# Seven-product feed-forwards: first roundings, low splits and the factor's columns in another order

## The chip, the cores and the metric

The kernel runs on one core of one Trainium2 chip. The metric is the device time of one execution in microseconds (us), as the median of several runs. The engines are TensorE (PE, its weight loads apart as PEld), VectorE (DVE), ScalarE (ACT), GpSimd (POOL) and SyncE (SP), which issues the loads of the weights.

## What is computed

The reference is a two-part transformer over 512 tokens of width 1024: a block with attention, a gated linear recurrence and two modulated feed-forwards, then a second block whose four feed-forwards are `x = x + 0.5 * swiglu(...)`. The change touches three of those four (`ffn1` and `ffn2` of layer 0, `ffn2` of layer 1):

```python
x = x + 0.5 * swiglu(rmsnorm_2(x, ffn1_norm[layer]), ffn1_w_gate[layer], ffn1_w_up[layer], ffn1_w_down[layer])
```

with a hidden width of 2816, all in float32.

## The kernel before

**Numbers and splits.** Every matrix operand is split in two: a high part, rounded by ScalarE to the matmul's reduced format (`split_hi`, L423 for weights), and a low part, the remainder, made by VectorE (`split_lo`, L436). A product of two split operands is three matmuls (high by high, high by low, low by high; L1742 to L1744 in the seven-product networks, L837 to L839 elsewhere). Weights are split in one fixed order of chunks for the whole kernel; ScalarE and VectorE each go through it in order, a few chunks ahead of TensorE.

**The seven-product networks** (`seven_ffn`, three of them, from 1936.9, 2449.8 and 3484.4 us) compute gate and value of a feed-forward in 11 units, each with seven smaller products instead of eight, as in Strassen's method. The products of a unit are A11, S1, S2, A12, S3, S4, A22. The four A are weights as loaded; S1 to S4 are sums and differences of weights that VectorE makes (`Stream.sum`, L451, L455, L459, L463). S2 needs S1; S3 and S4 need S2; each sum must be rounded by ScalarE and then split low by VectorE before TensorE may use it. One product is 24 matmuls of 256 columns. Units 0, 1, 2 run one after the other, then down projections (L837 to L839) and single units alternate, and units 9 and 10 again follow each other.

ScalarE keeps three partial results of a unit (`act_keep`, L1771), and applies two silus (`act_silu`, L1776): half 1 at the fifth product, half 0 at the seventh. VectorE adds and multiplies (`dve_even`, L1821 to L1841); its last step of a unit, L1841, needs the silu of half 0, and stands ahead of the sum S3 and the low split of S2 of the next unit.

**The junction.** The input of a network is normalised late: its blocks are made from the sums of the work before while that is still giving its eight outputs (`BlockFeed`, called for output m). For each pair p of outputs ScalarE scales (L1177) and rounds blocks (L1166); VectorE makes four differences (L1203, L1210 to L1213), the blocks' low parts (L1195), and adds squares (L1248, `dve_add`). The normalising factor itself comes later: TensorE sums the squares into columns (`pe_columns`, L1260), ScalarE takes the root (`act_root`, L1266, with a load of its function table where another one is active), VectorE inverts and makes a diagonal (`dve_diagonal`, L1271, L1273), TensorE spreads it (`pe_spread`, L1281), ScalarE copies it (`act_rstd`, L1286), and VectorE multiplies by it from the fifth product on (L1821, L1823). The residuals of the work before are L1499 and L1981.

Each engine works through its instructions in the order in which the code writes them, with waits on semaphores; nothing reorders them. All programs below are one such order for each engine.

Of the kernel before, what the change touches and what calls it, by code (L numbers as in the profile page):

```python
# [863 lines left out]
class Gather:  # L864
# [25 lines left out]
    def act(self, m, free=()):  # L890
        k = self.k
        for t in free:
            k.act.wait_ge(t)
        for si in range(self.ns):
            k.act.wait_ge(self.finished(m, si))
            if m > 1:
                k.act.wait_ge(self.added(m - 1 if si else m - 2, si))
            k.A.activation(self.slots[si][m % 2] if m else self.ACC[si], self.x[si][:, m, :], ACT.Square)\
                .then_inc(self.sem[0], 1)
        if m == 6:  # L900
            k.A.activation(k.SM[:, 103:104], k.eps(EPS), ACT.Sqrt).then_inc(self.sem[2], 1)
# [214 lines left out]
class BlockFeed:  # L1116
# [51 lines left out]
    def act(self, m, free=()):  # L1168
        k, (p, odd) = self.k, divmod(m, 2)
        for t in free:  # L1170
            k.act.wait_ge(t)
        if m > 5:
            k.stream.split_hi(self.first + m - 6)
        k.act.wait_ge(self.finished(m, 0))
        k.act.wait_ge(self.at("beside", 4 * p))
        k.act.wait_ge(self.low(p - 1, 1 if odd else 0))
        k.A.activation(self.Y[:, self.O if odd else self.E], k.X[:, m, :], ACT.Copy, scale=self.gain(m))\  # L1177
            .then_inc(self.sem["scaled"], 1)
        if odd and m < 7:
            self.act_hi(p, 1)  # L1180
            self.act_square(m)
        elif odd:
            self.act_hi(p, 2)
            self.act_hi(p, 1)
            self.act_square(m)
        else:
            if p:
                self.act_hi(p - 1, 2)
            self.act_hi(p, 0)
            self.act_square(m)  # L1190

    def dve_lo(self, p, part):
# [22 lines left out]
    def dve(self, m, free=()):  # L1215
        k, st, (p, odd) = self.k, self.k.stream, divmod(m, 2)
        for t in free:
            k.dve.wait_ge(t)
        if m == 7:
            self.dve_add(6)  # L1220
            st.split_lo(self.first + 1)
            self.dve_t234(p)
            st.sum(self.up, 0, "S2")
            self.dve_lo(p, 2)
            self.dve_lo(p, 1)
        elif odd:
            self.dve_add(m - 1)
            self.dve_t234(p)
            self.dve_lo(p, 1)
        else:  # L1230
            if m:
                self.dve_add(m - 1)
            if m == 6:
                st.sum(self.up, 0, "S1")
            self.dve_t1(p)
            if m == 6:
                st.split_lo(self.first)
            self.dve_lo(p, 0)
            if p:
                self.dve_lo(p - 1, 2)  # L1240

    def dve_add(self, m):
        k = self.k
# [442 lines left out]
def seven_ffn(k, up, down, following=None):  # L1686
# [3 lines left out]
    st, source = k.stream, k.feed  # L1690
# [8 lines left out]
    with ExitStack() as scope:  # L1699
# [16 lines left out]
        def pe_unit(u, c):  # L1716
            for q in range(7):
                w = st.operand(c + q, up, (u, PARTS[q]), 8)
                if q == 0:
                    x_bank[u], before = k.banks.take(ev.at(9 * u + 8))  # L1720
                elif q == 1:
                    y_bank[u], before = k.banks.take(ev.at(9 * u + 6))
                elif q == 3:
                    z_bank[u], before = k.banks.take(ev.at(9 * u + 1))
                elif q == 2:
                    before = sn.at(3 * u + 1)
                elif q == 4:
                    before = sn.at(3 * u + 3)
                elif q == 5:
                    before = sn.at(3 * u + 2)  # L1730
                else:
                    before = ev.at(9 * u + 3)
                k.pe.wait_ge(before)
                bank = (x_bank, y_bank, x_bank, z_bank, x_bank, y_bank, x_bank)[q][u]
                for f in range(2):
                    out = bank[:, 256 * f:256 * f + 256]
                    for p in range(4):
                        if u == 0:
                            k.pe.wait_ge(source.ready(p, blocks[q]))
                        bh, bl = (t[:, p, 256 * blocks[q]:256 * blocks[q] + 256] for t in (source.blocks.hi, source.blocks.lo))  # L1740
                        wh, wl = w.k(4 * f + p)
                        k.T.matmul(out, wh, bh, start=(q in (0, 1, 3) and f == 0 and p == 0), stop=False, skip_group_check=True)  # L1742
                        k.T.matmul(out, wh, bl, start=False, stop=False, skip_group_check=True)  # L1743
                        ins = k.T.matmul(out, wl, bh, start=False, stop=(p == 3), skip_group_check=True)  # L1744
                ins.then_inc(pd.sem, 1)
                st.used[c + q] = pd.at(7 * u + q + 1)
                if u == 0 and q == 1:
                    source.pe_columns()
                if u == 0 and q == 2:
                    source.pe_spread()  # L1750

        def pe_program():
# [13 lines left out]
        def act_keep(u, q):  # L1766

            src, slot = ((x_bank, 1), (y_bank, 2), (x_bank, 0))[q]
            k.act.wait_ge(hl.at(u - 1))
            k.act.wait_ge(pd.at(7 * u + q + 1))  # L1770
            k.A.activation(UT[:, u % 2, slot, :], src[u], ACT.Copy).then_inc(sn.sem, 1)  # L1771

        def act_silu(u, h):
            a = UT[:, u % 2, h, :]
            k.act.wait_ge(ev.at(9 * u + (2 if h else 7)))
            k.A.activation(a, a, ACT.Silu).then_inc(si_.sem, 1)  # L1776
# [7 lines left out]
        def act_program():  # L1784
            for t in arena:
                k.act.wait_ge(t)
            left = None
            for kind, j, m, d, c in steps:
                if kind == "up":
                    for q in range(7):  # L1790
                        if j == 0 and q == 2:
                            source.act_root()
                        st.split_hi(st.look(c + q))
                        if j == 0 and q == 3:
                            source.act_rstd()
                        if q < 3:
                            act_keep(j, q)
                        if q == 0 and left is not None:
                            act_hidden(left)
                        if q == 4:  # L1800
                            act_silu(j, 1)
                        if q == 6:
                            act_silu(j, 0)
                    left = j
                else:
                    st.split_hi(st.look(c))
                    if left is not None:
                        act_hidden(left)
                        left = None
                    if feed and j == 4 and m:  # L1810
                        feed.act(m - 1, [pd.at(7 * n_units)])
            if feed:
                feed.act(7)
# [41 lines left out]
        def dve_program():  # L1855
# [3 lines left out]
            for n, (kind, j, m, d, c) in enumerate(steps):  # L1859
                after = steps[n + 1][0:2] if n + 1 < len(steps) else None  # L1860
                if kind == "up":
                    for q in range(7):
                        if owed is not None:
                            dve_residual(*owed)
                            owed = None
                        if q == 1 and low is not None:
                            dve_hidden(low)
                            low = None
                        if q == 0 and left is not None:
                            dve_even(left, 7)  # L1870
                            left, low = None, left
                        if j == 0 and q == 4:
                            k.dve.wait_ge(source.rstd())
                        if q > 3:
                            dve_even(j, q)
                        if j == 0 and q == 0:
                            source.dve_add(7)
                        if q == 0:
                            st.split_lo(c + 1)
                            st.sum(up, j, "S3")  # L1880
                        if q == 1:
                            st.split_lo(c + 3)
                            st.sum(up, j, "S4")
                        if j == 0 and q == 2:
                            source.dve_diagonal()
                        st.split_lo(c + q + 2)
                        if after[0] == "up" and q == 5:
                            st.sum(up, after[1], "S1")
                        if after[0] == "up" and q == 6:
                            st.sum(up, after[1], "S2")  # L1890
# [2603 lines left out]
```

## Time and profile before

| | us |
|---|---|
| median of 3 runs | 3825.49 |
| lowest and highest run | 3821.24, 3825.62 |
| the profiled execution | 3836.61 |
| its span | 3835.3 |

| engine | busy us | share of the span |
|---|---|---|
| TensorE matmuls | 3706.9 | 97% |
| TensorE weight loads | 3118.8 | 81% |
| VectorE | 2354.2 | 61% |
| ScalarE | 1527.1 | 40% |
| GpSimd | 268.6 | 7% |

TensorE is the engine to look at; what the others do matters where it waits for them. A row of the timeline gives the start, the duration, the engine, the line and operation, and in brackets how long the engine stood idle before it and what released it. A VectorE or ScalarE instruction may start a little before the row ahead of it has ended.

### The profile page before, as it was taken

How to read it: one execution, taken by the hardware profiler on the slowest of the kernel's cores; microseconds unless marked ns; L12 is line 12 of the kernel's file. 1: busy time of each engine (PE TensorE's matmuls, PEld its weight loads, DVE VectorE, ACT ScalarE, POOL GpSimd, SP SyncE). 2: the span in 40 equal slices, each digit the busy share in tenths (PEclk: the TensorE clock that was granted, in tenths of full speed). 3: DMA queues.
4: the chain of work that ended last, by engine and by line, in shares of the span. 5: the costliest groups of instructions: out<-in, count | busy, mean ns of one | idle time of the engine just before them, and what ended most of it. 6: DMA issues, size and time to landing. Idle time of an engine off the chain costs nothing.

```text
span 3835.3 us, 50958 instructions
## 1 busy us (share of the span) xinstructions
PE 3706.9 (97%) x20580; PEld 3118.8 (81%) x20580; DVE 2354.2 (61%) x3602; ACT 1527.1 (40%) x2446; POOL 268.6 (7%) x209
## 2 busy tenths in 40 slices
PE   7999999999999998999999999999999999969999
PEld 4868778888888866788889986899977888748998
DVE  5446566765556446544488877888743444488886
ACT  3245443323234424323354445544432222475443
POOL 0000001860000010000000011000020000200000
PEclk8899999999999989999999999999999999999999
DMA  5200012333322201222233322333322222202332
GB/s 211 96 28 1 1 39 83 132 132 121 131 90 69 72 23 33 83 99 98 89 102 102 105 94 78 93 105 99 105 79 86 94 99 88 78 12 87 107 109 89
DMA packets 233146, 330.38 MB, mean 86 GB/s; under 512 B 14417, under 2 KB 151249, under 8 KB 232913
## 3 DMA queue, kind: packets, MB, share of 16 engines
q1 hardware_dynamic: 230320, 320.40, 25.4%
q10 hardware_dynamic: 2592, 6.74, 0.5%
q8 instruction: 163, 2.67, 0.3%
q14 instruction: 71, 0.57, 0.1%
HBM read 324.99 MB, written 2.10 MB: 85 GB/s over the span
## 4 chain that ended last, share of the span: by engine, by line
PE 85%; DVE 5%; ACT 2%; issue 1%; POOL 0%; ACTq 0%; DVEq 0%
PE ps L837 17%; PE ps L839 17%; PE ps L838 17%; PE ps L1742 5%; PE ps L1744 5%; PE ps L1743 5%; PE ps L2141 2%; PE ps L2126 1%; PE ps L2116 1%; PE ps L2117 1%; PE ps L2021 1%; PE ps L2022 1%; PE ps L2023 1%; DVE t L436 1%; PE ps L3234 1%
## 5 line engine op out<-in xcount | busy, mean ns | idle before, releaser
L837 PE MATMUL ps<-t 128*128 128x512 f32 (+1 forms) x2620 | 958.3, 366 | 4.3 <-DVE t L3636 2.7
L838 PE MATMUL ps<-t 128*128 128x512 f32 (+1 forms) x2620 | 951.3, 363 | 0.0
L839 PE MATMUL ps<-t 128*128 128x512 f32 (+1 forms) x2620 | 950.3, 363 | 0.0
L436 DVE TENSOR_TENSOR t<-t 128x1024 fp32r<-128x1024 f32 (+2 forms) x454 | 536.8, 1184 | 299.3 <-ACT t L423 296.3
L423 ACT ACTIVATE t<-t 128x1024 fp32r<-128x1024 f32 (+2 forms) x454 | 458.4, 1010 | 635.4 <-PE ps L839 419.7
L837 PEld LDWEIGHTS ps<-t 128*128 128x128 f32 x2620 | 499.5, 191 | 87.4 <-issue 6.7
L838 PEld LDWEIGHTS ps<-t 128*128 128x128 f32 x2620 | 499.4, 191 | 76.9 <-issue 1.9
L839 PEld LDWEIGHTS ps<-t 128*128 128x128 f32 x2620 | 498.9, 190 | 77.4
L1742 PE MATMUL ps<-blocks_hi,t 128*128 128x256 f32 x1392 | 393.6, 283 | 17.0 <-DVE t L436 16.6
L1743 PE MATMUL ps<-blocks_lo,t 128*128 128x256 f32 x1392 | 390.9, 281 | 0.0
L1744 PE MATMUL ps<-blocks_hi,t 128*128 128x256 f32 x1392 | 390.8, 281 | 0.0
L1742 PEld LDWEIGHTS ps<-blocks_hi,t 128*128 128x128 f32 x1392 | 263.8, 190 | 20.2 <-DVE t L436 18.9
L837 PE MATMUL ps<-tail_hi,t 128*128 128x512 f32 x672 | 270.4, 402 | 8.1 <-DVE t L436 8.1
L839 PE MATMUL ps<-tail_hi,t 128*128 128x512 f32 x672 | 264.5, 394 | 0.0
L1744 PEld LDWEIGHTS ps<-blocks_hi,t 128*128 128x128 f32 x1392 | 264.3, 190 | 0.0
L1743 PEld LDWEIGHTS ps<-blocks_lo,t 128*128 128x128 f32 x1392 | 263.1, 189 | 0.7
L838 PE MATMUL ps<-tail_lo,t 128*128 128x512 f32 x672 | 262.4, 391 | 0.0
L423 ACT ACTIVATE t<-raw_more 128x1024 fp32r<-128x1024 f32 (+2 forms) x123 | 111.0, 902 | 127.5 <-PE ps L1744 44.4
L837 PEld LDWEIGHTS ps<-tail_hi,t 128*128 128x128 f32 x672 | 126.8, 189 | 38.0 <-DVE t L436 9.1
L838 PEld LDWEIGHTS ps<-tail_lo,t 128*128 128x128 f32 x672 | 126.8, 189 | 31.0 <-issue 3.1
L839 PEld LDWEIGHTS ps<-tail_hi,t 128*128 128x128 f32 x672 | 126.6, 188 | 28.8
L756 DVE SCALAR_TENSOR_TENSOR t<-t 128x512 f32<-128x512 f32 x168 | 132.4, 805 | 12.6 <-DMA t<-w_ada 5.2
(484 smaller groups left out, 5835.5 us busy)
## 6 DMA issues: line engine op xcount, KB each, us to landing
t<-w_up SPq DMA_DIRECT2D x88, 512.0 KB, 3.5
t<-w_ada SPq DMA_DIRECT2D x160, 256.0 KB, 3.1
t<-w_s_up SPq DMA_DIRECT2D x138, 256.0 KB, 3.5
raw_more<-w_s_up SPq DMA_DIRECT2D x126, 256.0 KB, 3.5
t<-w_s_up SPq DMA_DIRECT2D x44, 512.0 KB, 3.3
t<-w_down SPq DMA_DIRECT2D x32, 512.0 KB, 3.5
raw_more<-w_s_down SPq DMA_DIRECT2D x54, 256.0 KB, 2.6
t<-w_s_down SPq DMA_DIRECT2D x42, 256.0 KB, 2.7
```

Source lines behind the costliest of these rows:

```text
L423: k.A.activation(self.pair(n)[0], self.slot(self.raw_at[n])[:, 0:self.size(n)], ACT.Copy)\
L436: k.V.tensor_tensor(lo, self.slot(self.raw_at[n])[:, 0:self.size(n)], hi.bitcast(F32), ALU.subtract).then_inc(self.lo_done.sem, 1)
L756: ins = k.V.scalar_tensor_tensor(out=acc, in0=self.slot(h), scalar=by, in1=acc, op0=ALU.mult, op1=ALU.add)
L837: k.T.matmul(out, wh, hh, start=(i == 0), stop=False)
L838: k.T.matmul(out, wh, hl, start=False, stop=False)
L839: ins = k.T.matmul(out, wl, hh, start=False, stop=(i == len(kts) - 1))
L1742: k.T.matmul(out, wh, bh, start=(q in (0, 1, 3) and f == 0 and p == 0), stop=False, skip_group_check=True)
L1743: k.T.matmul(out, wh, bl, start=False, stop=False, skip_group_check=True)
L1744: ins = k.T.matmul(out, wl, bh, start=False, stop=(p == 3), skip_group_check=True)
L2021: k.T.matmul(b, hh, w.hi[:, i, :], start=(q == 0 and i == 0), stop=False)
L2022: k.T.matmul(b, hh, w.lo[:, i, :], start=False, stop=False)
L2141: ins = k.T.matmul(b[:, 0:v.shape[1]], self.o(i)[:, c * 128:(c + 1) * 128], v, start=(c == 0), stop=(c == nb - 1))
```

## The change

In `BlockFeed.act`, ScalarE rounds the weights A11 ahead of output 6 as before, but S1 and S2 no longer at set places: S1 comes behind the blocks of output 6 and S2 between the two last blocks of output 7 (S2 was rounded in the network's first steps). In `BlockFeed.dve`, VectorE makes the sum S1 ahead of an add of squares, S1's low split behind the first block's low part of output 6 instead of ahead of output 7's differences, and S2's low split between the two last low parts of output 7 instead of in the network's first steps. The columns, the root, the diagonal, the spread and the copy of the factor each come one product later. In every unit of the three networks the silu of half 0 is ahead of the rounding of that step instead of behind it.

```diff
@@ BlockFeed.act
-        if m > 5:
-            k.stream.split_hi(self.first + m - 6)
+        if m == 6:
+            k.stream.split_hi(self.first)
...
             self.act_hi(p, 2)
+            k.stream.split_hi(self.first + 2)
             self.act_hi(p, 1)
             self.act_square(m)
         else:
             if p:
                 self.act_hi(p - 1, 2)
             self.act_hi(p, 0)
+            if m == 6:
+                k.stream.split_hi(self.first + 1)
             self.act_square(m)
@@ BlockFeed.dve
         if m == 7:
             self.dve_add(6)
-            st.split_lo(self.first + 1)
             self.dve_t234(p)
             st.sum(self.up, 0, "S2")
             self.dve_lo(p, 2)
+            st.split_lo(self.first + 2)
             self.dve_lo(p, 1)
...
-            if m:
-                self.dve_add(m - 1)
             if m == 6:
                 st.sum(self.up, 0, "S1")
+            elif m:
+                self.dve_add(m - 1)
             self.dve_t1(p)
             if m == 6:
                 st.split_lo(self.first)
             self.dve_lo(p, 0)
+            if m == 6:
+                st.split_lo(self.first + 1)
             if p:
                 self.dve_lo(p - 1, 2)
+            if m == 6:
+                self.dve_add(m - 1)
@@ seven_ffn, TensorE
-                if u == 0 and q == 1:
+                if u == 0 and q == 2:
                     source.pe_columns()
-                if u == 0 and q == 2:
+                if u == 0 and q == 3:
                     source.pe_spread()
@@ seven_ffn, ScalarE
                     for q in range(7):
-                        if j == 0 and q == 2:
+                        if q == 6:
+                            act_silu(j, 0)
+                        if j == 0 and q == 3:
                             source.act_root()
                         st.split_hi(st.look(c + q))
-                        if j == 0 and q == 3:
+                        if j == 0 and q == 4:
                             source.act_rstd()
...
-                        if q == 6:
-                            act_silu(j, 0)
@@ seven_ffn, VectorE
-                        if j == 0 and q == 2:
+                        if j == 0 and q == 3:
                             source.dve_diagonal()
```

What stands where is shown at three places of the second network. Line numbers after the change are 3 to 7 higher from `BlockFeed.act` on. In the rows t12 and raw_more are the weights and sums, t13 and hi_more their high parts, t14 and lo_more their low parts, t1 the residual stream, t2 and blocks_lo the blocks, t11 the squares, t10 and t7 the factor's columns and the factor, and t96 and t94 a unit's tile and its hidden result.

VectorE in the last two outputs ahead of the network, before: behind the residual come the add of squares, S1's low split, three differences, the sum S2, two low parts of blocks, an add, the sum S3 and S2's low split.

```order
L1195 TENSOR_TENSOR blocks_lo_78_14141<-t2,blocks_hi_77_14140 128x768
L1981 SCALAR_TENSOR_TENSOR t1<-ps,t1 128x512
L1248 TENSOR_TENSOR t11<-t11 128x512
L436 TENSOR_TENSOR t14<-t12,t13 128x1024
L1210 TENSOR_TENSOR t2<-t2 128x256
L1211 TENSOR_TENSOR t2<-t2 128x256
L1213 TENSOR_TENSOR t2<-t2 128x256
L455 TENSOR_TENSOR t12<-t12 128x1024
L1195 TENSOR_TENSOR blocks_lo_78_14141<-t2,blocks_hi_77_14140 128x768
L1195 TENSOR_TENSOR blocks_lo_78_14141<-t2,blocks_hi_77_14140 128x512
L459 TENSOR_TENSOR t12<-t12 128x1024
L436 TENSOR_TENSOR t14<-t12,t13 128x1024
```

The same stretch of VectorE after the change:

```order
L436 TENSOR_TENSOR t14<-t12,t13 128x1024
L1198 TENSOR_TENSOR blocks_lo_78_14141<-t2,blocks_hi_77_14140 128x768
L1255 TENSOR_TENSOR t11<-t11 128x512
L1988 SCALAR_TENSOR_TENSOR t1<-ps,t1 128x512
L1213 TENSOR_TENSOR t2<-t2 128x256
L1214 TENSOR_TENSOR t2<-t2 128x256
L1216 TENSOR_TENSOR t2<-t2 128x256
L455 TENSOR_TENSOR t12<-t12 128x1024
L1198 TENSOR_TENSOR blocks_lo_78_14141<-t2,blocks_hi_77_14140 128x768
L436 TENSOR_TENSOR t14<-t12,t13 128x1024
L1198 TENSOR_TENSOR blocks_lo_78_14141<-t2,blocks_hi_77_14140 128x512
L459 TENSOR_TENSOR t12<-t12 128x1024
```

S1's low split has moved ahead of the block's low part and of the residual, and S2's low split stands between the two last low parts, ahead of the sum S3.

ScalarE in the first unit of that network, before: the rounding of S3, a kept product, the root with its table load, the rounding of S4, a kept product, the rounding of A22, the copy of the factor.

```order
L423 ACTIVATE t13<-t12 128x1024
L1771 ACTIVATE t96<-ps 128x512
L1266 ACT_TABLE_LOAD
L1266 ACTIVATE t10<-ps,t10 128x4
L423 ACTIVATE t13<-raw_more_15_49 128x1024
L1771 ACTIVATE t96<-ps 128x512
L423 ACTIVATE t13<-t12 128x1024
L1286 ACTIVATE t7<-ps 128x512
L423 ACTIVATE hi_more_16_50<-raw_more_15_49 128x1024
L1776 ACT_TABLE_LOAD
L1776 ACTIVATE t96<-t96 128x512
```

And after:

```order
L423 ACTIVATE t13<-t12 128x1024
L1778 ACTIVATE t96<-ps 128x512
L423 ACTIVATE t13<-raw_more_15_49 128x1024
L1778 ACTIVATE t96<-ps 128x512
L1273 ACT_TABLE_LOAD
L1273 ACTIVATE t10<-ps,t10 128x4
L423 ACTIVATE t13<-t12 128x1024
L423 ACTIVATE hi_more_16_50<-raw_more_15_49 128x1024
L1293 ACTIVATE t7<-ps 128x512
L1783 ACT_TABLE_LOAD
L1783 ACTIVATE t96<-t96 128x512
```

The root with its load has moved behind the rounding of S4 and the third kept product, and the copy of the factor behind the next unit's first rounding.

ScalarE where unit 0 ends and unit 1 begins, before: two roundings (S1 and S2 of unit 1), the silu of half 0, the rounding of A12, a kept product and the rounding of the hidden result.

```order
L423 ACTIVATE t13<-raw_more_15_49 128x1024 x2
L1776 ACTIVATE t96<-t96 128x512
L423 ACTIVATE t13<-raw_more_15_49 128x1024
L1771 ACTIVATE t96<-ps 128x512
L1781 ACTIVATE t94<-t96 128x2x2x256
```

And after:

```order
L423 ACTIVATE t13<-raw_more_15_49 128x1024
L1783 ACTIVATE t96<-t96 128x512
L423 ACTIVATE t13<-raw_more_15_49 128x1024 x2
L1778 ACTIVATE t96<-ps 128x512
L1788 ACTIVATE t94<-t96 128x2x2x256
```

The silu stands between the roundings of S1 and S2 of the next unit instead of behind both.

## Rows read from the trace of the kernel before

**Rows 1.** The page, part 1: busy time, share and count of each engine.

```profile
PE 3706.9 (97%) x20580; PEld 3118.8 (81%) x20580; DVE 2354.2 (61%) x3602; ACT 1527.1 (40%) x2446; POOL 268.6 (7%) x209
```

**Rows 2.** Table of waits, TensorE: who waited for whom, us, times, longest.

```profile
PE ps L1742 <- DVE t L436: 16.6, 13, 1.7
```

**Rows 3.** Table of waits, VectorE, same columns.

```profile
DVE t L1841 <- ACT t L1776: 9.4, 9, 1.0
```

**Rows 4.** Timeline, VectorE, second network, unit 0 to unit 1.

```profile
2475.09 0.69 DVE L1835 TENSOR_TENSOR t<-t 128x512 f32<-128x512 f32 x1
...
2476.83 1.22 DVE L455 TENSOR_TENSOR raw_more<-raw_more 128x1024 f32<-128x1024 f32 x1
2477.97 0.68 DVE L1838 TENSOR_TENSOR t<-ps,t 128x512 f32<-128x512 f32 x1
2479.70 0.69 DVE L1841 TENSOR_TENSOR t<-t 128x512 f32<-128x512 f32 x1 [1.05 <-ACT t L1776]
2480.31 1.22 DVE L459 TENSOR_TENSOR raw_more<-t,raw_more 128x1024 f32<-128x1024 f32 x1
2481.45 1.22 DVE L436 TENSOR_TENSOR t<-raw_more,t 128x1024 fp32r<-128x1024 f32 x1
```

**Rows 5.** Timeline, ScalarE, the same stretch.

```profile
2478.08 1.06 ACT L423 ACTIVATE t<-raw_more 128x1024 fp32r<-128x1024 f32 x1 [2.53 <-DVE raw_more L455]
2479.05 0.62 ACT L1776 ACTIVATE t<-t 128x512 f32<-128x512 f32 x1
```

**Rows 6.** Timeline, TensorE, the same stretch: S1's last, S2's first matmul.

```profile
2481.16 0.28 PE L1744 MATMUL ps<-blocks_hi,t 128*128 128x256 f32 x1
2482.72 0.39 PE L1742 MATMUL ps<-blocks_hi,t 128*128 128x256 f32 x1 [1.28 <-DVE t L436]
```

**Rows 7.** Timeline, VectorE, second network, junction and first unit.

```profile
2445.79 1.22 DVE L451 TENSOR_TENSOR t<-t 128x1024 f32<-128x1024 f32 x1
...
2448.05 1.56 DVE L1195 TENSOR_TENSOR blocks_lo<-t,blocks_hi 128x512 fp32r<-128x512 f32 x2 [0.70 <-ACT blocks_hi L1166]
...
2453.38 1.22 DVE L455 TENSOR_TENSOR t<-t 128x1024 f32<-128x1024 f32 x1
...
2457.72 1.22 DVE L436 TENSOR_TENSOR t<-t 128x1024 fp32r<-128x1024 f32 x1
...
2460.11 1.23 DVE L463 TENSOR_TENSOR raw_more<-raw_more,t 128x1024 f32<-128x1024 f32 x1
2461.25 0.17 DVE L1271 RECIPROCAL t<-t 128x4 f32<-128x4 f32 x1
...
2467.40 0.69 DVE L1821 TENSOR_TENSOR t<-t,ps 128x512 f32<-128x512 f32 x1 [2.98 <-issue]
...
2470.17 0.69 DVE L1826 TENSOR_TENSOR t<-t,ps 128x512 f32<-128x512 f32 x1 [0.22 <-PE ps L1744]
```

**Rows 8.** Timeline, ScalarE: the root in the second and the third network.

```profile
2459.40 1.28 ACT L1266 ACT_TABLE_LOAD   x1
2460.69 0.26 ACT L1266 ACTIVATE t<-ps,t 128x4 f32<-128x4 f32 x1
...
3493.85 0.26 ACT L1266 ACTIVATE t<-ps,t 128x4 f32<-128x4 f32 x1
```

**Rows 9.** Timeline, TensorE, second network, first unit: S1's last, columns, S2, spread.

```profile
2455.36 0.28 PE L1744 MATMUL ps<-blocks_hi,t 128*128 128x256 f32 x1
...
2456.81 1.02 PE L1260 MATMUL ps<-t 128*128 128x1 f32 x8 [1.17 <-DVE t L1248]
2458.99 0.43 PE L1742 MATMUL ps<-blocks_hi,t 128*128 128x256 f32 x1 [1.16 <-DVE t L436]
...
2463.45 1.02 PE L1281 MATMUL ps<-t 128*128 128x512 f32 x2
```

**Rows 10.** Stretch, length, busy of PE, PEld, DVE, ACT, POOL; clock, DMA, GB/s.

```profile
1973.00:1993.00 20.00, 20.00 (x168) 19.86 (x168) 18.41 (x20) 9.32 (x13) 0.00 (x0) 1.00 0.26 79
1945.99:1954.20 8.21, 7.05 (x34) 6.59 (x35) 7.54 (x8) 5.61 (x9) 0.00 (x0) 0.58 0.02 6
```

## The prediction

> **What bounds the kernel now.** I read the page first: TensorE is busy for 97% of the span [rows 1], so a change can only save where TensorE stands idle or runs at its lower clock. The table of waits then says where the three seven-product networks leave it idle: 13 times for 16.6 us before a product's first matmul, always for a low split of VectorE (L436) [rows 2]. I place these waits with TensorE's timeline. One comes in each of the nine places where a unit follows a unit directly (0 to 1, 1 to 2 and 9 to 10 of each network), always ahead of the third product S2; three come ahead of S2 of a network's first unit, one ahead of S1 of the first network's first unit.
>
> The direct transitions: the matmul before the gap starts at 2481.16, the next at 2482.72, 1.44 us more than the usual step [rows 6]. A product of 24 matmuls takes 2.83 us at full clock (168 matmuls in 20.0 us at granted clock 1.00) [rows 10]. VectorE is what is late, and in its own chain it loses 1.05 us each time at L1841, waiting for a silu: 9.4 us in nine waits [rows 3, 4]. The silu (L1776, 2479.05) stands on ScalarE behind the first rounding of S2 (2478.08), which in turn waits for the sum S2 that VectorE makes at 2476.83 [rows 4, 5]. So VectorE waits for a silu which waits for VectorE's own sum, though its input was ready at 2475.78, when L1835 ended.
>
> In a network's first unit the low part of S2 starts only at 2457.72, so that S2 starts at 2458.99, while S1's last matmul started at 2455.36 [rows 7, 9].
>
> **Part 1, the silu ahead of the rounding.** ScalarE now runs the silu at about 2475.8 to 2476.5, during VectorE's next split, and the rounding of S2 at 2478.08 as before, because it still waits for the sum. VectorE's L1841 follows L1838 (2477.97) after the usual 0.61 us (as L459 after L1841) instead of at 2479.70: 1.73 less 0.61 is 1.12 us, and the low split of S2 moves from 2481.45 to 2480.33 [rows 4]. It needs the rounding, which ends at 2479.14 [rows 5]: 1.19 us of slack cover that. TensorE waits 1.44 us there, so 1.12 is all real, and 0.32 of wait remains. Nine places give 9 x 1.12 = **10.1 us**. Where a unit is followed by down projections, no such gap is in the trace, and the rounding that now stands behind the silu has over a microsecond until VectorE uses it; I cost it at nothing. If VectorE could be early enough to close the gaps whole, the bound is 1.44 plus some 0.1 for the slow matmul after each: 13.9 us. The bound below is nothing gained, and what slides is named under the rivals.
>
> **Part 2, the junction, worked through in the second network** (times as if the part before were unchanged). VectorE makes the sum S1 0.60 us earlier, since an add of squares (0.60) moved behind it: 2445.19. The low part of the first block of the last pair starts at 2447.45 (2448.05 less 0.60) [rows 7]. ScalarE rounds S1 behind that block's rounding, so its low split comes at 2448.40; then the other low part, the add, the last residual (2451.0, about 1 us later than now), the next add, the three differences, and the sum S2 at 2453.50 against 2453.38 [rows 7]. So the earlier S1 gives nothing ahead of S2; but behind that sum only one low part of a block is left. S2's low split starts at 2455.83, held 0.3 us by its rounding, against 2457.72 [rows 7]. S2 can start at 2457.10 against 2458.99 [rows 9]. S1 is through at 2455.48, so TensorE waits 1.6 us in one piece here, where it now waits, takes the factor's columns (1.02) and waits again.
>
> The columns now follow S2 (2459.9 to 2461.0, with 0.2 for the slow start), and A12 runs to about 2464.0. Now the root. On ScalarE it stands behind the rounding of S4 and the third kept product. VectorE makes the sum S4 at 2460.56 against 2460.11 now; the rounding comes at 2461.81, the copy at 2462.76, the load of the root's table at 2463.36, the root 1.29 later at 2464.65 (the present load and root are 1.29 apart) [rows 8]. VectorE, which waits for it in order, makes the reciprocal at 2464.95 instead of 2461.25 [rows 7], and the low split of S4 is queued behind that wait; it still ends over two us before its product. The spread can start at 2465.9: TensorE waits 1.9 us after A12. The spread takes 1.02 [rows 9], the copy of the factor some 0.6, as the silu of the same size [rows 5], and so ends at 2467.6, and VectorE's first multiplication by it (L1821) starts at 2467.65 against 2467.40. There VectorE now loses 0.2 to TensorE before L1826; then it does not, and L1826 falls at 2470.12 against 2470.17 [rows 7]. So what the earlier S2 brings is given back at the root: **0.1 us**. TensorE arrives at the next unit's S2 0.6 us ahead of VectorE, so VectorE's 0.1 and part 1's 1.12 count, and not what TensorE alone gained.
>
> The first network has the same order and table load, but its down projections are shorter, so the last residual and S2's sum come some 0.6 us late; S2 still starts over 1 us earlier, and the root again waits for the sum S4, not for TensorE. I take **0.1 us**. In the third network the root needs no table load: its row has none ahead of it, the root table is still loaded from the work before [rows 8]. There the root, the reciprocal, the spread and L1826 all come 1.29 earlier than worked out above: **1.4 us**. TensorE's bound there is about 0.7 earlier still, so the gain stays.
>
> The Trainium skill (ScalarE: Activation LUTs, section "What ACT_TABLE_LOAD costs") gives a load 1.28 us and as much again, 1.38, for a drain. The load's 1.28 agrees with our row [rows 8]; the drain is not seen between the load and the root, and by that page the sum would be, as an estimate, some 2.8 us smaller.
>
> **Sum.** 10.1 + 0.1 + 0.1 + 1.4 = 11.7 us. The profiled execution took 3836.6 (its span is 3835.3), which makes 3824.9; it lies 11.1 above the median of the runs, 3825.5. The lost stretches are instruction chains, so I take the same 11.7 off the median: **3813.8 us**, 0.31% less. What follows a network depends on TensorE's end and shifts along; the loads of weights are released by low splits, of which only S4's is more than a microsecond later, with twelve to spare.
>
> **Rivals.** *The root is later still* (0.08). The table load holds ScalarE for twice its 1.29 before the root. Then two networks lose 1.3 each: 11.7 - 2.6 = 9.1, 3816.4. Against it: the root follows the load at once [rows 8]. The Trainium skill's section just named is the rule behind this case.
>
> *Another wait takes the silu's place* (0.12). If the rounding of S2 slides by more than its 1.19 us of slack behind the silu, VectorE waits for it instead of for the silu, at the same place in its chain. For it: it is the next work on ScalarE and ends latest. Against it: it is bound by the sum, at 2478.08 as now. Only part 2 is left, 1.6 us: 3823.9.
>
> *The clock stays low* (0.06, slower). After the first unit's waits TensorE runs at half its clock: the stretch from the columns to the end of S2 and the spread in the first network had a granted clock of 0.58 [rows 10], which is mostly the 1.2 GHz level. The change makes one longer wait of two short ones and a wait at the spread that was none. If that leaves two further products per network at the low level, each costs 2.83 more; less the 0.6 in which TensorE waits for VectorE anyway that is 5.1 per network, 15.3 in all, and 3.6 slower net: 3829.1. It is slower than now from 4.5 us of additional slow matmul time per network. Against it: after the 1.44 us waits only one or two matmuls are slow [rows 6].
> The Trainium skill (TensorE: Matmul & The Clock Gate, Part 1) calls the low clock the default which activity releases; that is this rival's rule, and the 0.58 bears it out for one stretch.
>
> **How the numbers follow.** The forecast has a chance of 0.74, the rivals 0.08, 0.12 and 0.06. The range runs from 3810.0 (all nine gaps closed: 13.9 + 1.6) to 3820.5 (only half of part 1, none of part 2); it takes in the late root and leaves out the two rivals beyond, 0.18. A measurement can tell about 0.2%, 7.7 us, from no change; the forecast loses 0.02 to that, the other wait lies within it. Faster 0.80, same 0.14, slower 0.06.
>
> **What would show it.** After the change VectorE should have no wait for a silu at its last product, and TensorE's nine gaps before S2 should be 0.3 to 0.5 us. In the first units S2 should start 1 to 2 us earlier; in the first two networks TensorE should wait 1 to 2 us before the spread's two matmuls and gain nothing by L1826, in the third hardly wait. I am wrong if the gaps keep their 1.4 us, if the stall before S2 or the spread is followed by more than a product of slow matmuls, or if time outside the three networks moves.

## The result and the profile after

Twenty runs of each kernel: 3830.15 us before (median), **3822.51 us** after, ratio 0.9982 with a 95% interval of 0.9976 to 0.9988. That is 6.9 us faster (4.6 to 9.2); the two medians are 7.6 apart. The forecast was 11.7 us faster, 3813.8. Of the 8.7 us between 3813.8 and 3822.5, 4.7 are the kernel before itself, whose median was 3825.5 in the three runs that I started from. The other 4 (4.8 by the ratio) are the subject here. Two slow executions, one of 11718 us of the kernel before and one of 6405 us of the last kernel below, stand in no ratio.

One profiled execution of each isn't enough to see 7 us: the spans differ by 15.0 us (3835.3 and 3820.3), and some 7 us of that lie outside the three networks, in work that the change does not touch. From the second network's first matmul to the third's it is 1034.6 us before, 1027.4 after, and 1030.7 to 1031.3 in most of the kernels below. So I measure inside the networks, from the first matmul of A11 to the first of S2 of the next unit (called distance below), and from unit to unit. Where the order of work is the same, such distances mostly agree within 0.1 us between kernels; from unit 1 to unit 2 a few differ by 0.3. Taken whole, from the first A11 to the last product, the three networks together became 8.1 us shorter.

The page, part 1, for [rows 1], after:

```profile
PE 3699.1 (97%) x20580; PEld 3112.5 (81%) x20580; DVE 2356.3 (62%) x3602; ACT 1523.1 (40%) x2446; POOL 267.1 (7%) x209
```

The table of waits after, for [rows 2, 3] (L1749 is the old L1742, L1778 the old L1771, L1828 the old L1821; L1273 is the root, L1278 the reciprocal behind it, L1293 the copy of the factor; who waited for whom, total us, times, longest):

```profile
PE ps L1749 <- ACT t L1778: 11.0, 3, 5.4
...
PE ps L1749 <- DVE t L436: 1.7, 3, 0.6
...
DVE t L1278 <- ACT t L1273: 6.1, 3, 2.6
...
DVE t L1828 <- ACT t L1293: 4.4, 3, 2.2
```

Of 13 waits for a low split (16.6 us) three are left with 1.7 us, and VectorE's nine waits for a silu are gone. In their place stands a row that the prediction does not know: TensorE waits three times, 11.0 us in all, for the **kept copy** that ScalarE makes (L1778).

**Where a unit follows a unit**, second network, unit 0 to unit 1, for [rows 4 to 6], VectorE after:

```profile
2472.12 1.22 DVE L455 TENSOR_TENSOR raw_more<-raw_more 128x1024 f32<-128x1024 f32 x1
2473.26 0.69 DVE L1845 TENSOR_TENSOR t<-ps,t 128x512 f32<-128x512 f32 x1
2473.86 0.69 DVE L1848 TENSOR_TENSOR t<-t 128x512 f32<-128x512 f32 x1
2474.45 1.22 DVE L459 TENSOR_TENSOR raw_more<-t,raw_more 128x1024 f32<-128x1024 f32 x1
2475.59 1.23 DVE L436 TENSOR_TENSOR t<-raw_more,t 128x1024 fp32r<-128x1024 f32 x1
```

L1848 (the old L1841) now follows 0.60 us behind L1845; before, it came 1.73 behind. ScalarE there, and TensorE:

```profile
2471.10 0.63 ACT L1783 ACTIVATE t<-t 128x512 f32<-128x512 f32 x1 [0.26 <-DVE t L1842]
2473.37 2.01 ACT L423 ACTIVATE t<-raw_more 128x1024 fp32r<-128x1024 f32 x2 [1.64 <-DVE raw_more L455]
```

```profile
2476.03 0.28 PE L1751 MATMUL ps<-blocks_hi,t 128*128 128x256 f32 x1
2476.87 0.39 PE L1749 MATMUL ps<-blocks_hi,t 128*128 128x256 f32 x1 [0.56 <-DVE t L436]
```

The step across the gap, from S1's last matmul to S2's first, is 0.84 us here instead of 1.56; it is 0.82 to 0.84 at the three places from unit 0 to unit 1, where TensorE arrives a little early, and 0.42 or 0.43 at the other six. From this S2 to the S2 one unit later, 21.33 us became 20.20.

**The first unit**, second network, for [rows 7 to 9]. A11 starts at 2444.41 there (2449.83 before). VectorE after:

```profile
2448.08 1.22 DVE L455 TENSOR_TENSOR t<-t 128x1024 f32<-128x1024 f32 x1
...
2450.43 1.23 DVE L436 TENSOR_TENSOR t<-t 128x1024 fp32r<-128x1024 f32 x1 [0.26 <-ACT t L423]
...
2459.84 0.18 DVE L1278 RECIPROCAL t<-t 128x4 f32<-128x4 f32 x1 [2.31 <-ACT t L1273]
...
2462.99 0.69 DVE L1828 TENSOR_TENSOR t<-t,ps 128x512 f32<-128x512 f32 x1 [1.11 <-ACT t L1293]
```

The sum S2 starts 3.67 us after A11 and its low split 6.02 after, as predicted (3.67 and 6.00). TensorE:

```profile
2449.95 0.28 PE L1751 MATMUL ps<-blocks_hi,t 128*128 128x256 f32 x1
2453.01 0.36 PE L1749 MATMUL ps<-blocks_hi,t 128*128 128x256 f32 x1 [2.78 <-ACT t L1778]
...
2456.59 0.41 PE L1750 MATMUL ps<-blocks_lo,t 128*128 128x256 f32 x1
2456.80 0.41 PE L1751 MATMUL ps<-blocks_hi,t 128*128 128x256 f32 x1
...
2457.44 0.95 PE L1267 MATMUL ps<-t 128*128 128x1 f32 x8
2458.25 0.36 PE L1749 MATMUL ps<-blocks_hi,hi_more 128*128 128x256 f32 x1
...
2461.16 1.02 PE L1288 MATMUL ps<-t 128*128 128x512 f32 x2
```

S2 starts at 2453.01, 8.60 us after A11 (predicted 7.27), though its low split ended at 2451.66. Then it takes 4.43 us instead of 2.83, most of its matmuls 0.21 apart instead of 0.12. The spread follows A12 with no wait, 16.75 us after A11. ScalarE there, and the root in the third network:

```profile
2450.82 0.61 ACT L1156 ACTIVATE t<-t 128x512 f32<-128x512 f32 x1
2451.34 1.04 ACT L423 ACTIVATE hi_more<-raw_more 128x1024 fp32r<-128x1024 f32 x1
2452.29 0.57 ACT L1778 ACTIVATE t<-ps 128x512 f32<-128x512 f32 x1
...
2457.64 0.60 ACT L1778 ACTIVATE t<-ps 128x512 f32<-128x512 f32 x1 [0.15 <-PE ps L1751]
2458.25 1.28 ACT L1273 ACT_TABLE_LOAD   x1
2459.55 0.26 ACT L1273 ACTIVATE t<-ps,t 128x4 f32<-128x4 f32 x1
...
3485.82 0.26 ACT L1273 ACTIVATE t<-ps,t 128x4 f32<-128x4 f32 x1 [0.19 <-PE ps L1267]
```

L1778 at 2452.29 is the kept copy of A11. S2 is accumulated into A11's bank (`before = sn.at(3 * u + 1)` in `pe_unit`), so it may not start before this copy has been taken; and ScalarE takes it only behind the last rounding of the blocks, a square and the rounding of A12. The kernel before shows the same copy of A11, in the second network:

```profile
2457.18 0.57 ACT L1771 ACTIVATE t<-ps 128x512 f32<-128x512 f32 x1
```

It ended there at 2457.75, ahead of the low split that S2 then waited for, but behind the 2457.10 at which the prediction lets S2 start.

The load of the root's table at 2458.25 follows the third kept copy, and that copy (2457.64) waited 0.15 us for the end of S2. In the third network, where no table is loaded, the root waits for TensorE's columns.

### The profile page after: what moved, and what is told of

Read it like the earlier page. It is cut to its first block, busy times and chain, and to the rows that moved or that the text cites. A ratio compares the mean times of both kernels' runs of the same rounds, so it can differ in the third digit from the quotient of the medians.

```text
span 3820.3 us, 50961 instructions
## 1 busy us (share of the span) xinstructions
PE 3699.1 (97%) x20580; PEld 3112.5 (81%) x20580; DVE 2356.3 (62%) x3602; ACT 1523.1 (40%) x2446; POOL 267.1 (7%) x209
## 4 chain that ended last, share of the span: by engine, by line
PE 83%; DVE 6%; ACT 2%; issue 1%; DMA 0%; POOL 0%; ACTq 0%; DVEq 0%
PE ps L837 17%; PE ps L839 17%; PE ps L838 17%; PE ps L1749 5%; PE ps L1751 5%; PE ps L1750 5%; PE ps L2148 2%; PE ps L2133 1%; PE ps L2123 1%; PE ps L2124 1%; PE ps L2028 1%; PE ps L2030 1%; PE ps L2029 1%; DVE t L436 1%; PE ps L3241 1%
## 5 line engine op out<-in xcount | busy, mean ns | idle before, releaser
L1749 PE MATMUL ps<-blocks_hi,t 128*128 128x256 f32 x1392 | 394.4, 283 | 13.5 <-ACT t L1778 11.0
L1749 PEld LDWEIGHTS ps<-blocks_hi,t 128*128 128x128 f32 x1392 | 263.7, 189 | 17.3 <-issue 12.2
```

## The experiments

The theories, by letters that the expectations use: **K**, S2 waits for the kept copy behind A12's rounding. **R**, the root behind the rounding of S4 is what takes the gain back. **F**, the factor one product later costs by itself. **C**, the wait before S2 leaves TensorE at its lower clock, and that sets the spread.

**The silu alone** (the kernel before with part 1 only):

```diff
+                        if q == 6:
+                            act_silu(j, 0)
                         if j == 0 and q == 2:
                             source.act_root()
                         st.split_hi(st.look(c + q))
...
-                        if q == 6:
-                            act_silu(j, 0)
```

> The kernel before with the silu of half 0 ahead of the rounding, and nothing else of the change. Theory K (the other part of the change costs time): each of the nine gaps ahead of S2 goes from 1.56 to about 0.43 us, so 9 x 1.13 = 10.1 us less than the kernel before, a ratio of 0.9973, and about 2 us less than the changed kernel. Rival (the junction gained the 1.6 us that were forecast and the silu is worth less): 5 to 6 us less than the kernel before, and slower than the changed kernel.

Ratio 0.9981 (0.9972 to 0.9990), which is 7.3 us (3.8 to 10.7). Inside the networks it gains 10.0 us at the nine places: 1.22, 1.14 and 1.10 in the distances from A11 and 6.5 in the six others, with all nine steps across the gap 0.41 to 0.43. Taken whole, the networks are 11.6 us shorter; the first and the second are a further 0.5 and 1.1 us shorter in stretches without such a gap, and why stays open.

**Everything but the silu** (the changed kernel with the silu back):

```diff
-                        if q == 6:
-                            act_silu(j, 0)
                         if j == 0 and q == 3:
                             source.act_root()
                         st.split_hi(st.look(c + q))
...
+                        if q == 6:
+                            act_silu(j, 0)
```

> The changed kernel with the silu of half 0 back behind the rounding. Theory K: from A11 of a network to S2 of its next unit it takes 36.5, 33.6 and 33.6 us in the three networks, against 36.1, 32.9 and 32.8 before: 1.8 us slower in all than the kernel before, a ratio of 1.0005, with the nine gaps at 1.5 us. Rival (as forecast): 0.1, 0.1 and 1.4 us less than before at the same places, 1.6 faster in all.

Ratio 1.0004 (0.9995 to 1.0013); the distances from A11 are 36.62, 33.58 and 33.58, against 36.13, 32.89 and 32.83 before: 1.9 us worse in all. The interval of the runs takes in a gain of 1.6 too, so it rests on the distances, which are of one execution each, that part 2 does not give the predicted 1.6 but costs about as much.

**The kept copy of A11 ahead of A12's rounding** (the changed kernel and this):

```diff
+                        if j == 0 and q == 0:
+                            act_keep(j, q)
                         st.split_hi(st.look(c + q))
...
-                        if q < 3:
+                        if q < 3 and not (j == 0 and q == 0):
                             act_keep(j, q)
```

> The changed kernel with one step moved: in a network's first unit ScalarE copies the kept product of A11 ahead of the rounding of A12 instead of behind it. Theory K (S2 accumulates into A11's bank and so waits for that copy; in the changed kernel the copy, not S2's low split, ends last): S2 of the second network starts 7.6 us after the unit's first matmul instead of 8.6, and its wait is put down to VectorE's low split; from A11 to the next unit's S2 it is 0.3 us less in the first two networks, where the root still holds the spread, and 0.9 less in the third; 1.5 us less in all than the changed kernel. Rival R (what the earlier S2 brings is lost at the root behind S4's rounding alone): S2 starts at 7.6 too, but the distances to the next unit's S2 stay within 0.1 us in all three networks.

Ratio 0.9976 (0.9966 to 0.9986); distances 34.92, 31.84, 31.53. VectorE and ScalarE of this kernel, second network (A11 at 2444.37), and TensorE:

```profile
2450.39 1.22 DVE L436 TENSOR_TENSOR t<-t 128x1024 fp32r<-128x1024 f32 x1 [0.26 <-ACT t L423]
...
2451.30 0.57 ACT L1778 ACTIVATE t<-ps 128x512 f32<-128x512 f32 x1
2451.77 1.05 ACT L423 ACTIVATE hi_more<-raw_more 128x1024 fp32r<-128x1024 f32 x1
...
2459.23 0.26 ACT L1273 ACTIVATE t<-ps,t 128x4 f32<-128x4 f32 x1
```

```profile
2452.01 0.35 PE L1749 MATMUL ps<-blocks_hi,t 128*128 128x256 f32 x1 [1.83 <-ACT t L1778]
...
2454.92 0.95 PE L1267 MATMUL ps<-t 128*128 128x1 f32 x8
...
2460.58 1.10 PE L1288 MATMUL ps<-t 128*128 128x512 f32 x2 [1.78 <-DVE t L1280]
```

S2 starts 0.96 us earlier, 7.64 after A11: the copy moved and S2 moved with it, which confirms K. One part of the expectation missed: the wait is still put down to the copy and not to the low split. The copy now ends at 2451.87, behind the low split's 2451.61, since a square still stands ahead of it, so some 0.3 us of K's cost stays. In this network S2 also runs at full clock, and behind it nearly all that the prediction drew is in the trace: the root 14.86 us after A11 (predicted 14.82), TensorE waiting 1.78 before the spread (1.9), the spread at 16.21 (16.07). In the third network S2 starts at 7.65 too, but at a granted clock of 0.68, so this run moves the copy and, in one network only, the clock as well.

**And the root ahead of the rounding of S4** (that kernel and this):

```diff
-                        if j == 0 and q == 3:
+                        if j == 0 and q == 2:
                             source.act_root()
```

> The kernel keep_first with one more step moved: the root stands on ScalarE ahead of S4's rounding again, while columns, diagonal, spread and copy stay a product later. Theory K with R (two steps of ScalarE's order take the junction's gain, the kept product before S2 and the rounding of S4 before the root): TensorE has no wait at the spread, VectorE's first multiplication by the factor comes about 2 us earlier than in the changed kernel, and from A11 to the next unit's S2 it is 30.5 us instead of 32.5 in the second and third network; about 6 us less than the changed kernel in all. Rival (TensorE's lower clock after the wait before S2 holds the chain): 1.5 us less, as keep_first.

Ratio 0.9973 (0.9964 to 0.9983); distances 34.94, 30.45, 29.98. In the second network S2 ran at full clock in both kernels, and the 1.4 us gained are the root's: once S2 is early, the root is what is late. The third network's 1.6 us do not show that. In the kernel with only the copy ahead the spread follows A12 there with no wait:

```profile
3491.30 0.28 PE L1751 MATMUL ps<-blocks_hi,lo_more 128*128 128x256 f32 x1
3491.41 1.02 PE L1288 MATMUL ps<-t 128*128 128x512 f32 x2
```

So TensorE was late there and not the root: S2 had run at a granted clock of 0.68, and with the root ahead it ran at 1.00. What the root costs in the third network stays open. In the first nothing changes. R is a cost, shown in one network, and it stands behind K.

**The factor's place.** The changed kernel with the factor a product earlier, and the silu alone with the factor a product later:

```diff
-                if u == 0 and q == 2:
+                if u == 0 and q == 1:
                     source.pe_columns()
-                if u == 0 and q == 3:
+                if u == 0 and q == 2:
                     source.pe_spread()
```

Root, copy and diagonal move likewise; the second kernel has the opposite edit.

> The changed kernel with the factor (columns, root, diagonal, spread and its copy) back at its old products; order of the splits and the silu as changed. Distance from A11 to the next unit's S2 in the three networks, after the change 35.39, 32.46, 32.45 us. Theory K+F (S2 waits for the kept copy of A11, and the factor one product later costs by itself, because the spread then ends later in TensorE's chain): S2 still starts 8.60 us after A11 in networks two and three and 11.2 in the first, but the spread stands behind S2, 4.4 us later as in the kernel before, at about 13.1, so the distances fall to about 34.8, 31.2, 31.2, some 3.1 us less in all. Rival K alone (the kept copy is the only cost, the factor's place is indifferent): 35.4, 32.5, 32.5 as after the change.

> The kernel before with the silu moved and the factor one product later; order of the splits as before, so the kept copy of A11 is no longer last before S2. Theory K+F: S2 starts at 9.2 us after A11 (11.3 in the first network) as before, and the distance to the next unit's S2 is that start plus what follows it in the changed kernel (32.46 - 8.60 = 23.86, 35.39 - 11.22 = 24.17): about 35.4, 33.0, 33.0 us, 3.1 more in all than with the silu moved alone. If S2 runs at full clock behind its wait, 1.2 less in that network. Rival K alone: 34.9, 31.75, 31.7, as with the silu moved alone.

With the factor early the distances are 36.67, 32.05 and 32.05: the second and third are 0.4 shorter than after the change, not 1.3, and the first is 1.3 longer, not shorter. My expectation missed. TensorE of that kernel (second network) and VectorE show why:

```profile
2447.33 0.28 PE L1751 MATMUL ps<-blocks_hi,t 128*128 128x256 f32 x1
2450.38 1.16 PE L1267 MATMUL ps<-t 128*128 128x1 f32 x8 [2.78 <-DVE t L1255]
2451.40 0.56 PE L1749 MATMUL ps<-blocks_hi,t 128*128 128x256 f32 x1
```

```profile
2447.81 1.23 DVE L436 TENSOR_TENSOR t<-t 128x1024 fp32r<-128x1024 f32 x1 [0.26 <-ACT t L423]
2448.95 0.69 DVE L1198 TENSOR_TENSOR blocks_lo<-t,blocks_hi 128x512 fp32r<-128x512 f32 x1
2449.55 0.68 DVE L1255 TENSOR_TENSOR t<-t 128x512 f32<-128x512 f32 x1
```

In the new order the last add of squares (L1255) stands behind the low split of S2, so the columns wait for it, and S2, behind them on TensorE, with it. The two halves of part 2 belong together: an early split of S2 needs the columns behind S2.

With the factor late and nothing else the distances are 35.18, 33.05 and 33.05 against 34.91, 31.75 and 31.73, which is F as expected in the second and third network (33.0). S2 starts at 9.16 us as before, and behind it:

```profile
2455.80 0.42 PE L1742 MATMUL ps<-blocks_hi,t 128*128 128x256 f32 x1 [3.35 <-DVE t L436]
...
2460.26 0.95 PE L1260 MATMUL ps<-t 128*128 128x1 f32 x8
2461.07 0.36 PE L1742 MATMUL ps<-blocks_hi,hi_more 128*128 128x256 f32 x1
...
2463.99 0.59 PE L1281 MATMUL ps<-t 128*128 128x512 f32 x1
```

The columns, which had run inside the wait, now take 0.81 us of TensorE's own time, and the spread comes 17.35 us after A11 instead of 13.6. That costs 2.9 us over the three networks; an S2 that starts earlier has to pay for it.

**The factor early with the kept copy ahead, and the columns alone early with copy and root ahead** (the edits shown above, together; the second takes of the last one only the lines on the columns):

> The changed kernel with the kept copy of A11 ahead of A12's rounding and the factor back at its old products. Theory K+F: the two costs are separate and both go: the columns fill part of the wait, S2 starts at about 8.0 us after A11 in networks two and three and at 10.3 in the first, the spread follows 2.9 to 4.4 us later, at 11 to 12.5, distances about 33.9, 30.0 to 30.7, 30.0 to 30.7; about 5 us less in all than after the change, and some 5 us less than with the silu moved alone is the most it can be. Rival (VectorE and ScalarE set the end of the first unit once S2 is early): not below the 30.0 to 30.5 of the kernel with the root moved ahead, and 34.9 in the first network.

> The kernel with the kept copy and the root ahead (distances 34.94, 30.45, 29.98 us), with the four column matmuls back behind S1, in TensorE's wait; the spread stays behind A12. If TensorE's chain sets the spread (theory F), A12 follows S2 directly and the spread comes 0.5 to 1.0 us earlier: 33.9 to 34.4, 29.4 to 30.0, 29.4 to 30.0. If small matmuls in the wait leave TensorE at its lower clock for most of S2, as in the kernel before (4.4 us from S2 to the spread), S2 takes 1.5 us longer and the distances are 34.9, 31 and 31.

Both missed, for the reason just shown: the columns wait for the add of squares, S2 starts 9.5 to 9.9 and 9.5 to 9.7 us after A11 in the later two networks (12.9 in the first), and the distances are 36.63, 32.05, 33.63 and 37.01, 32.47, 32.45. Ratios 0.9987 (0.9978 to 0.9996) and 0.9988 (0.9979 to 0.9997).

**TensorE kept busy during the wait.** Extra matmuls between S1 and S2 of each first unit, into the bank that the columns clear later, in the changed kernel (44 in the first network and 22 in the others, as shown) and in the one with copy and root ahead (38 and 15):

```diff
+    def pe_fill(self, n):
...
+        for _ in range(n):
+            k.T.matmul(self.bank[:, 0:256], self.blocks.hi[:, 0, 0:128], self.blocks.hi[:, 0, 0:256], start=True, stop=True)
...
+                if u == 0 and q == 1:
+                    source.pe_fill({"s_up10": 44}.get(up, 22))
                 if u == 0 and q == 2:
                     source.pe_columns()
```

> The changed kernel with extra matmuls (their result is thrown away) between S1 and S2 of each network's first unit, 44 in the first network and 22 in the others, so that TensorE is busy during its wait for the kept copy. After the change S2 starts 11.22, 8.60, 8.60 us after A11 and takes 4.4 to 4.75 us, nearly all its matmuls 0.21 apart instead of 0.118. Theory C (the wait in one piece lowers the clock for most of S2, and TensorE's chain then sets the spread): S2 starts at the same time, its matmuls are 0.118 apart, the columns come 2.9 us after S2's start, and the distance from A11 to the next unit's S2 falls by up to 1.5 us per network, from 35.39, 32.46, 32.45 to about 33.9 to 34.7, 31.0 to 31.8, 31.0; less in the first two, where the root's table is loaded. Rival (the slow matmuls cost nothing because ScalarE's and VectorE's order of work sets the spread): S2 fast, distances unchanged to 0.2.

> The same extra matmuls (38 in the first network, 15 in the others) in the kernel with the kept copy and the root ahead, whose distances are 34.94, 30.45, 29.98 us. Theory C: only the first network has a slow S2 there (5.2 us), so it falls to about 32.6 to 33.5 and the others stay within 0.3; 1.5 to 2.5 us less in all. Rival: no network changes by more than 0.3.

In the changed kernel S2 starts at the same 8.60 us after A11 (11.23 in the first network), but the distances fall to 34.48, 31.86 and 30.92, by 0.91, 0.60 and 1.53; ratio 0.9971 (0.9960 to 0.9983). S2 as stretches (length; busy time of PE, PEld, DVE, ACT, POOL; granted clock; DMA share, GB/s), after the change and with the extra matmuls, second network:

```profile
2453.00:2457.45 4.45, 4.44 (x25) 4.45 (x26) 4.42 (x4) 2.57 (x3) 0.00 (x0) 0.62 0.00 0
```

```profile
2450.01:2452.92 2.91, 2.90 (x25) 2.91 (x25) 2.88 (x3) 1.54 (x2) 0.00 (x0) 1.00 0.00 0
```

That is C. In the second network the spread now waits 0.83 us for VectorE's diagonal and comes at 16.22; in the third, where no table is loaded, at 15.22. In the kernel with copy and root ahead, only the first network had a slow S2 (clock 0.50 for 5.23 us); with the extra matmuls its distance falls from 34.94 to 33.08, and the others stay at 30.45 and 29.98. At ratio **0.9966** (0.9952 to 0.9979) this is the best kernel measured; its interval overlaps that of the change, but inside the networks it is 6.8 us shorter.

The three distances from A11 added up, and the ratio to the kernel before:

| kernel | sum, us | ratio |
|---|---|---|
| before | 101.85 | 1 |
| after | 100.30 | 0.9982 |
| silu alone | 98.39 | 0.9981 |
| all but the silu | 103.78 | 1.0004 |
| after, kept copy ahead | 98.29 | 0.9976 |
| after, kept copy and root ahead | 95.37 | 0.9973 |
| after, factor early | 100.77 | 0.9984 |
| after, factor early, kept copy ahead | 102.31 | 0.9987 |
| after, copy and root ahead, columns early | 101.93 | 0.9988 |
| silu alone, factor late | 101.28 | 0.9987 |
| after, extra matmuls | 97.26 | 0.9971 |
| copy and root ahead, extra matmuls | 93.51 | 0.9966 |

The interval of every ratio below 1 overlaps that of the change, so the order among these kernels rests on the distances, which are of one execution each.

## Why the prediction was wrong

**Part 1 was right.** 1.12 us at each of nine places was predicted, and the silu alone gave 10.0 us for 10.1 inside the networks, at all the places that were named, with the rounding of S2 waiting for its sum as before. The rival that another wait takes the silu's place did not come.

**The step that failed is "S2 can start at 2457.10".** In the second network, in us after A11 (what was predicted is its times less 2449.83, and for the last line the distance before, 32.89, less 0.1 and 1.12):

| | predicted | after | kept copy ahead | extra matmuls |
|---|---|---|---|---|
| low split of S2 | 6.00 | 6.02 | | |
| S2 starts | 7.27 | 8.60 | 7.64 | 8.60 |
| columns | 10.1 | 13.03 | 10.55 | 11.51 |
| root | 14.8 | 15.14 | 14.86 | 14.87 |
| spread | 16.07 | 16.75 | 16.21 | 16.22 |
| next unit's S2 | 31.67 | 32.46 | 31.84 | 31.86 |

Two terms were left out, each in sight beforehand. First, I listed only S2's operand among the things S2 waits for, and not its bank: the kept copy of A11, which ended before the low split in the kernel before and so showed in no table of waits. It costs 1.33 us. Second, I let S2 run in 2.83 us, the time of a product at full clock, with 0.2 for a slow start, though it took 4.46 in the trace before, from 2458.99 to the spread at 2463.45 [rows 9]. That slow product stayed at 4.43, another 1.4 us. Together, with columns that took 0.2 less than I gave them, they make TensorE 2.6 us late at the spread, where I had it wait 1.9; the 0.7 left over is nearly all of the 0.8 that the network fell short. The extra matmuls alone bring the predicted root and spread back, though S2 starts as late as after the change (last column). The column of the kept copy has the second term gone too, as S2 ran at full clock there; in the third network, where it did not, the copy alone gave 0.92 us.

The root's own chain was sized rightly: 14.86 where S2 ends early. After the change it came 0.28 later, as the third kept copy ahead of it waited for the end of the slow S2.

**The third network's 1.4 us** fell for the same reason, and more of it: without a table load the root leaves TensorE only 0.7 us of slack ("TensorE's bound there is about 0.7 earlier still, so the gain stays"), and TensorE was 2.6 us late, some 1.9 beyond it. The distance was 32.45 where 30.31 was forecast. With the extra matmuls it is 30.92.

**The first network** was to start S2 over 1 us earlier. It started 0.07 earlier, at 11.22; with the kept copy ahead 1.02 earlier, at 10.27. The wait in one piece was 5.41 us, and S2 took 4.75.

**The sum.** The distances gained 1.55 us instead of 4.96, the six other places 6.5 instead of 6.7: 8.05 for 11.7, and 6.9 by the runs. The two rivals on the first unit were near the cause and priced wrongly: the root is not late by itself, as long as TensorE is later, and the clock took one slow product that was slow before, not two new ones. With the silu no network became slower than before; without it all three did, by 0.5 to 0.75 us.

The Trainium skill (ScalarE: Activation LUTs, "What ACT_TABLE_LOAD costs") adds a drain of 1.38 us to a load's 1.28. The trace differs: in the rows above the root starts 1.30 us after its load begins, so the load alone is paid. The Trainium skill (TensorE: Matmul & The Clock Gate, Part 1) holds that the low clock is the default and that activity releases it; matmuls whose result nobody reads raised S2's granted clock from 0.62 to 1.00, which agrees.

## What to carry to other kernels

When an instruction moves earlier, write down every wait that it has, its operands and the bank or buffer that it writes to, and for each the place of the releaser in its own engine's queue; a wait that was never last shows in no table until the others are gone. Look up how long the moved product takes now, not what it takes elsewhere: behind a long wait a product took half as long again, and matmuls that fill the wait, though thrown away, gave 3.0 us here. And where one add, here that of the squares, is pushed back to make room, look which engine reads its result in order ahead of the work that was to gain.

## What was not expected of the hardware

Idle for 1.3 us, TensorE had one or two slow matmuls behind it [rows 6]; idle for 2.8 us in one piece, it took 4.43 us for S2 in the second and the third network (granted clock 0.62 and 0.61), and 4.44 in the kernel with all but the silu (0.62 in both). Between them it went both ways within one execution: with the kept copy ahead, and the same idle time of 1.83 us ahead of S2, the second network's S2 ran at a granted clock of 1.00 and the third's at 0.68; with the root ahead too, and again 1.83 us, both ran at 1.00. The kernel with the kept copy ahead:

```profile
2452.01:2454.92 2.91, 2.91 (x25) 2.91 (x26) 2.91 (x4) 1.75 (x2) 0.00 (x0) 1.00 0.05 14
3483.24:3487.33 4.09, 4.09 (x24) 4.09 (x25) 4.05 (x5) 2.35 (x3) 0.00 (x0) 0.68 0.00 1
```

What decides there stays open, as does why the work between the networks differs by some us from one execution to another.
